# Shift products turned round at their old place, and the matrix-memory layer's data prepared earlier, in a float32 stack of three transformer blocks

## What was changed

- Shift products: instead of weights as the stationary operand and two columns of shift moving (32 matmuls), the two shift columns are stationary and 256 weight columns move (16 matmuls). The result is two rows; ScalarE copies them to `shr` after its third tile, and two small matmuls at the end of the chunk turn them to columns and add the two.
- The norm's sum matmul stands after tile 4 instead of tile 2, but for the very first norm. Three semaphores of n_final become one that counts (left out below).
- Matrix memory: row maxima are written out and the first two loads made ahead of the ml_o weight loads; GpSimd starts its steps before ml_o's first subtraction; the first scores are put inside the last ml_v chunk and their weighting before its drain; the two PSUM pairs change places; the head output comes last in its step of VectorE; the first ml_o chunk waits for one step less.
- Waits moved or halved: first chunks of out and ml_v can start on half of `wl`; the first attention scores wait for one chunk of sb_k instead of two; a transposition of the gated layer comes after half a gate chunk; the modulation products of an up stage (`ada_dve`) come at the end of its body.

```diff
--- before.py
+++ after.py
@@ -107,7 +107,7 @@
         gsc = sb("gsc", [P, KT])
-        shs, wsh = sb("shs", [P, KT, 2], R), sb("wsh", [P, 2])
+        shs, wsh, shr = sb("shs", [P, KT, 2], R), sb("wsh", [P, 2]), sb("shr", [2, 256])
         small = sb("small", [P, 256])
...
@@ -330,6 +332,9 @@
                     a.activation(xh[:, k, :], XN[:, k % 2, :], ACT.Copy).then_inc(xh_done, 1)
+                if k == 2 and name in SHIFTED:
+                    a.wait_ge(sh_mm, 2 * SHIFTED[name] + 1)
+                    a.activation(shr[:, :], aux[0:2, 1, 0:256], ACT.Copy).then_inc(sh_row, 1)
                 if k == 4:
@@ -344,18 +349,24 @@
                 p.wait_ge(gq_acc, KT)
-                p.matmul(aux[:, 2, :], cm("ones"), GQ_ACC, start=True, stop=True).then_inc(s("gq_sum"), 1)
+                p.matmul(aux[:, 2, :], cm("ones"), GQ_ACC, start=True, stop=True).then_inc(f_step, 1)
 
...
             p.wait_ge(sh_lo, SHIFTED[name] + 1)
+            for k in range(KT):
+                for w in (wh, wl):
+                    mm = p.matmul(aux[0:2, 1, 0:256], shs[:, k, :], w[:, slot, k * 256:(k + 1) * 256],
+                                  start=(k == 0 and w is wh), stop=(k == KT - 1 and w is wl),
+                                  skip_group_check=True)
+            mm.then_inc(sh_mm, 1)
+
+        def shift_sum_pe(p, name):
+
+            p.wait_ge(sh_row, SHIFTED[name] + 1)
             for m in range(2):
-                for k in range(KT):
-                    at = k * 256 + m * P
-                    for w in (wh, wl):
-                        mm = p.matmul(aux[:, 1, 2 * m:2 * m + 2], w[:, slot, at:at + P], shs[:, k, :],
-                                      start=(k == 0 and w is wh), stop=(k == KT - 1 and w is wl),
-                                      skip_group_check=True)
+                mm = p.matmul(aux[:, 1, 256 + m:257 + m], shr[:, m * P:(m + 1) * P], cm("ones")[0:2, 0:1],
+                              start=True, stop=True, skip_group_check=True)
             mm.then_inc(sh_mm, 1)
@@ -383,10 +394,12 @@
                     mm.then_inc(mm_done, 1)
-                if k == 2:
+                if k == (2 if c else 4):
                     norm_sum_pe(p, name)
...
                     shift_pe(p, name, slot)
+            if name in SHIFTED:
+                shift_sum_pe(p, name)
 
@@ -404,9 +417,8 @@
                 v.tensor_tensor(both, both, rstd, ALU.mult).then_inc(rn_step, 1)
-                v.wait_ge(sh_mm, q + 1)
-                v.tensor_reduce(wsh[:, :], aux[:, 1, 0:4].rearrange("p (m x) -> p m x", x=2), AX_X, ALU.add
-                                ).then_inc(sh_sum, 1)
+                v.wait_ge(sh_mm, 2 * q + 2)
+                v.tensor_copy(wsh[:, :], aux[:, 1, 256:258]).then_inc(sh_sum, 1)
                 v.wait_ge(rn_step, q + 1)
...
@@ -486,7 +498,11 @@
             def body(c, slot, l):
-                p.wait_ge(lo_done, c + 1)
+                in_halves = stage == "ml_v" and is_static(l) and l == 0
+                if in_halves:
+                    p.wait_ge(half_lo, 4)
+                else:
+                    p.wait_ge(lo_done, c + 1)
                 if stage in UP_N and not (is_static(l) and l < 2):
@@ -507,11 +523,15 @@
                     for tb in range(TB):
+                        if tb == 2 and mid:
+                            mid()
                         if kind == "T":
...
                         for k in range(KT):
+                            if in_halves and tb == 0 and k == KT // 2:
+                                p.wait_ge(lo_done, c + 1)
                             for w, part in passes:
@@ -531,7 +551,10 @@
 
-                p.wait_ge(lo_done, c + 1)
+                if stage == "out":
+                    p.wait_ge(half_lo, 3)
+                else:
+                    p.wait_ge(lo_done, c + 1)
                 p.wait_ge(drained, c - 1)
@@ -540,6 +563,8 @@
                             p.wait_ge(*ready(k))
+                        if stage == "out" and m == 0 and k == KT // 2:
+                            p.wait_ge(lo_done, c + 1)
                         at = k * 256 + m * P if kind == "F" else k * P
@@ -708,8 +733,6 @@
                 f = l + n0
-                if stage in ADA_OF:
-                    ada_dve(v, stage, slot, l)
                 if first:
@@ -727,6 +750,8 @@
                                 zh[:, bass.ds(l, 1), :].bitcast(F), ALU.subtract).then_inc(drained, 1)
+                if stage in ADA_OF:
+                    ada_dve(v, stage, slot, l)
             chunk_loop(v, stage, body)
@@ -875,7 +900,7 @@
                 if u < 2:
-                    p.wait_ge(drained, end_of("sb_k"))
+                    p.wait_ge(drained, C0["sb_k"] + 1)
                 else:
@@ -1138,8 +1163,8 @@
             gate_pe(p, 1, 0)
+            gate_pe(p, 1, 1, 0, 4)
             turn()
-            gate_pe(p, 1, 1, 0, 4)
             scores(0)
@@ -1854,20 +1879,23 @@
         def pv_bank(n):
-            return pairs[:, 2 * (n % 2):2 * (n % 2) + 2, :]
+            return pairs[:, 2 * ((n + 1) % 2):2 * ((n + 1) % 2) + 2, :]
 
...
 
-        def ml_load(sp):
+        def ml_load_out(sp):
 
...
             sp.wait_ge(mx_out, 32)
-            for hf in range(MN // 2):
+
+        def ml_load(sp, first, last):
+
+            for hf in range(first, last):
                 pr, half = hf // 2, hf % 2
@@ -1903,19 +1931,22 @@
 
+        def ml_score_pe(p, n):
+            pr, tb = n // TB, n % TB
+            if n:
+                p.wait_ge(k_s, 2 * n)
+            else:
+                p.wait_ge(m_utc, 2)
+                p.wait_ge(m_silu, 4)
+            for i in range(TB):
+                for j in range(2):
+                    r = 64 * j
+                    mm = p.matmul(MS_PS[:, j, i, :], MQK[r:r + 64, 4 + pr, i * P:(i + 1) * P],
+                                  MQK[r:r + 64, pr, tb * P:(tb + 1) * P], start=True, stop=True,
+                                  skip_group_check=True)
+            mm.then_inc(scored, 1)
+
         def ml_pe(p):
-            def score(n):
-                pr, tb = n // TB, n % TB
-                if n:
-                    p.wait_ge(k_s, 2 * n)
-                for i in range(TB):
-                    for j in range(2):
-                        r = 64 * j
-                        mm = p.matmul(MS_PS[:, j, i, :], MQK[r:r + 64, 4 + pr, i * P:(i + 1) * P],
-                                      MQK[r:r + 64, pr, tb * P:(tb + 1) * P], start=True, stop=True,
-                                      skip_group_check=True)
-                mm.then_inc(scored, 1)
-
             def values(n):
@@ -1929,14 +1960,12 @@
 
-            p.wait_ge(m_utc, 2)
-            p.wait_ge(m_silu, 4)
-            score(0)
-            p.wait_ge(drained, end_of("ml_v"))
             p.wait_ge(m_one, 1)
...
                 if n + 1 < MN:
-                    score(n + 1)
+                    ml_score_pe(p, n + 1)
+                if n < 2:
+                    p.wait_ge(drained, C_V + 3 + n)
                 values(n)
@@ -1983,6 +2012,15 @@
 
+        def ml_weighted_dve(v, n):
+            tb = n % TB
+            v.wait_ge(k_e, n + 1)
+            v.wait_ge(scored, AN + n + 1)
+            for d, i0, i1 in ((0, 0, tb + 1), (1, tb, TB)):
+                e = ME[n % 3][:, :, d + i0:d + i1, :].rearrange("p j b t -> p j (b t)")
+                v.scalar_tensor_tensor(e, aux[:, 0:2, i0 * P:i1 * P], SB_D ** -0.5, e, ALU.mult, ALU.mult
+                                       ).then_inc(k_s, 1)
+
         def ml_dve(v):
@@ -1991,17 +2029,9 @@
 
-            for n in range(MN + 2):
+            for n in range(1, MN + 2):
                 if n < MN:
-                    tb = n % TB
-                    v.wait_ge(k_e, n + 1)
-                    v.wait_ge(scored, AN + n + 1)
-                    for d, i0, i1 in ((0, 0, tb + 1), (1, tb, TB)):
-                        e = ME[n % 3][:, :, d + i0:d + i1, :].rearrange("p j b t -> p j (b t)")
-                        v.scalar_tensor_tensor(e, aux[:, 0:2, i0 * P:i1 * P], SB_D ** -0.5, e, ALU.mult, ALU.mult
-                                               ).then_inc(k_s, 1)
-                    if tb == TB - 1 and n > TB:
-                        head_out(n // TB - 1)
+                    ml_weighted_dve(v, n)
                 if n >= 2:
@@ -2020,6 +2050,8 @@
                     v.reciprocal(M_RC[q % 3], M_DEN[q % 2]).then_inc(k_rc, 1)
+                if n % TB == TB - 1 and TB < n < MN:
+                    head_out(n // TB - 1)
             head_out(ML_H // 2 - 1)
@@ -2091,8 +2123,10 @@
                 if stage == "ml_o":
+                    ml_load_out(sp)
+                    ml_load(sp, 0, 2)
                     chunk_loop(sp, stage, body, hi=2)
-                    ml_load(sp)
+                    ml_load(sp, 2, MN // 2)
                     chunk_loop(sp, stage, body, lo=2)
@@ -2129,10 +2163,17 @@
                                     ).then_inc(lo_done, 1)
-                if stage == "ml_o":
```

(31 more changed lines are left out.)

## The computation

```python
def modulate(h, shift, scale):
    return h * (1.0 + scale[:, None, :]) + shift[:, None, :]

def mlstm_chunkwise(q, k, v, log_i, log_f):
    ...
    def step(carry, inp):
        C, n, m = carry
        qj, kj, vj, ij, fj = inp
        b = jnp.cumsum(fj, axis=-1)
        a = b + m[..., None]
        D = jnp.where(lower, b[..., :, None] - b[..., None, :] + ij[..., None, :], -jnp.inf)
        m_t = jnp.maximum(a, jnp.max(D, axis=-1))
        w_inter = jnp.exp(a - m_t)
        s = jnp.einsum('bhtd,bhsd->bhts', qj, kj) * jnp.exp(D - m_t[..., None])
        num = jnp.einsum('bhts,bhsv->bhtv', s, vj) + w_inter[..., None] * jnp.einsum('bhvd,bhtd->bhtv', C, qj)
        den = jnp.sum(s, axis=-1) + w_inter * jnp.einsum('bhd,bhtd->bht', n, qj)
        h = num / jnp.maximum(jnp.abs(den), jnp.exp(-m_t))[..., None]
        ...

def second_block(x, c, ada_w, ...):
    cond = jax.nn.silu(c)
    for layer in range(DEPTH_2):
        mod = cond @ ada_w[layer] + ada_b[layer]
        sh1, sc1, g1, sh2, sc2, g2 = jnp.split(mod, 6, axis=-1)
        h = modulate(rms_norm_2(x), sh1, sc1)
        # y = pool_attention_mixer(h, ...) in layer 0, mlstm_mixer(h, ...) in layer 1
        x = x + g1[:, None, :] * y
        h = modulate(rms_norm_2(x), sh2, sc2)
        x = x + g2[:, None, :] * swiglu(h, ffn_w1[layer], ffn_w3[layer], ffn_w2[layer])
    return x
```

## Baseline

| what | value |
|---|---|
| time, median of 3 | 1977.65 us (1975.4 to 1978.67) |
| profiled execution: time / span | 1981.39 / 1979.6 us |
| TensorE busy | 1927.2 us (97%) |
| VectorE, ScalarE, GpSimd busy | 46%, 38%, 39% |
| mean granted TensorE clock | 0.985 |
| TensorE waits for L2010 (values' sums) in the matrix memory | 4.1 us in 3 |
| TensorE waits for L725 at the first up stage | 3.8 us |
| TensorE waits for GpSimd's wl: stage out / ml_v | 1.9 / 1.3 us |
| TensorE waits in the first mixing layer: L883 for L598 / L1082 for L1313 | 1.3 / 1.7 us |

### Its profile

One profiled execution on the slowest core, in us unless ns is written; L12 is line 12 of the kernel. 1 busy time (PEld: TensorE's weight loads), 2 busy tenths in 40 slices (PEclk: granted clock), 3 DMA queues, 4 the chain that ended last, 5 costly groups with the idle time before them and its releaser, 6 DMA issues.

```text
span 1979.6 us, 24596 instructions
## 1 busy us (share of the span) xinstructions
PE 1927.2 (97%) x9394; PEld 1574.4 (80%) x9394; DVE 913.4 (46%) x1227; ACT 743.3 (38%) x927; POOL 769.9 (39%) x225
## 2 busy tenths in 40 slices
PE   7999999999999999979999999999999999999999
PEld 5878778778888888845888888888987788888887
DVE  5344533676514644756776226528754271111111
ACT  5344434443322335336432222234266442222221
POOL 2232314444344434200334344344394433434433
PEclk9999999999999999989999999999998999999999
DMA  5221212445435434101455255432321223223223
GB/s 181 79 66 63 67 62 67 167 149 194 147 114 206 179 122 155 68 0 39 161 184 184 88 186 193 146 111 79 107 76 55 85 85 104 74 92 124 85 80 101
DMA packets 46366, 223.91 MB, mean 113 GB/s; under 512 B 4928, under 2 KB 9280, under 8 KB 31696
## 3 DMA queue, kind: packets, MB, share of 16 engines
q1 hardware_dynamic: 33184, 174.85, 25.5%
q10 hardware_dynamic: 13104, 47.98, 6.8%
HBM read 220.68 MB, written 2.13 MB: 113 GB/s over the span
## 4 chain that ended last, share of the span: by engine, by line
PE 55%; issue 34%; POOL 8%; DVE 2%; ACT 1%; DMA 0%; POOLq 0%; ACTq 0%; DVEq 0%; SPq 0%
PE pairs L502 28%; PE pairs L526 11%; POOL wl L2130 8%; PE pairs L545 2%; PE pairs L517 2%; PE pairs L1927 2%; PE pairs L830 2%; PE pairs L484 2%; PE pairs L837 1%; PE aux L1914 1%; PE pairs L377 1%; PE pairs L378 1%; PE pairs L379 1%; PE aux L356 0%; PE aux L895 0%
## 5 line engine op out<-in xcount | busy, mean ns | idle before, releaser
L2130 POOL TENSOR_TENSOR wl<-raw,wh 128x2048 fp32r<-128x2048 f32 (+2 forms) x171 | 704.9, 4122 | 1172.2 <-ACT wh L463 1172.2
L502 PE MATMUL pairs<-xh,wh 128*128 128x512 f32 x1176 | 462.0, 393 | 6.1 <-DVE aux L725 3.8
L502 PE MATMUL pairs<-xh,wl 128*128 128x512 f32 x1176 | 459.5, 391 | 0.0
L502 PE MATMUL pairs<-xl,wh 128*128 128x512 f32 x1176 | 459.2, 390 | 0.0
L463 ACT ACTIVATE wh<-raw 128x2048 fp32r<-128x2048 f32 x171 | 326.7, 1911 | 344.4 <-PE pairs L526 212.9
L502 PEld LDWEIGHTS pairs<-xh,wh 128*128 128x128 f32 x1176 | 222.0, 189 | 55.0 <-DVE aux L725 4.8
L502 PEld LDWEIGHTS pairs<-xh,wl 128*128 128x128 f32 x1176 | 221.8, 189 | 47.0 <-issue 1.2
L502 PEld LDWEIGHTS pairs<-xl,wh 128*128 128x128 f32 x1176 | 221.9, 189 | 46.5
L526 PE MATMUL pairs<-zl,wh 128*128 128x512 f32 x518 | 201.6, 389 | 0.0
L526 PE MATMUL pairs<-zh,wl 128*128 128x512 f32 x518 | 201.6, 389 | 0.0
L526 PE MATMUL pairs<-zh,wh 128*128 128x512 f32 x518 | 201.5, 389 | 0.0
(11 more groups left out here) (318 smaller groups left out, 2992.3 us busy)
## 6 DMA issues: line engine op xcount, KB each, us to landing
raw<-in_w SPq DMA_DIRECT2D x113, 1024.0 KB, 5.0
arena<-in_ada ACTq DMA_DIRECT2D x88, 512.0 KB, 4.2
raw<-in_w SPq DMA_DIRECT2D x48, 704.0 KB, 4.1
raw<-in_w SPq DMA_DIRECT2D x14, 512.0 KB, 3.6
arena<-in_ada SPq DMA_DIRECT2D x8, 512.0 KB, 5.2
arena<-mx_rows SPq DMA_DIRECT2D x16, 256.0 KB, 3.5
h<-in_xT SPq DMA_DIRECT2D x4, 512.0 KB, 8.9
outT<-h SPq DMA_DIRECT2D x8, 256.0 KB, 5.4
```

The costliest lines, as they stand in the source:

```text
L502: mm = p.matmul(pairs[:, 2 * slot + m, :], w[:, slot, at:at + P], src[part][:, k, :], start=(k == 0 and w is wh and part == 0), stop=(k == ...
L2130: g.tensor_tensor(wl[:, slot, 0:w], raw[:, slot, 0:w], wh[:, slot, 0:w].bitcast(F), ALU.subtract).then_inc(lo_done, 1)
```

## Expected

TensorE, busy 97% of the span, was taken as the bound: only its idle time, cheap matmuls and slow-clock stretches could give time back. Savings of 10 + 12 + 6 = 28 us, less 3, made 25 us: 1953 us, range 1942 to 1967.

## Measured

The edit saved 1.4% of the run time.

The changed kernel takes 1947.39 us (median of 4, 1943.69 to 1948.57) against 1978.16 us of the kernel before in the same session; the ratio is 0.9859, 95% interval 0.9839 to 0.9879: 30.8 us less. The profiled span went from 1979.6 to 1946.8 us.

The account below looks back on a forecast made before the run.

Parts of the forecast that it names:

- Shift products: Three shifted norms: shorter matmuls and a kept clock save 3 to 4 us each, almost nothing in n_final; about 10 us.
- Matrix memory: Matrix-memory stage: idle time and slow clock at opening and end, earlier GpSimd steps, later head output; about 12 us saved.
- small waits: Waits in out, ml_v, first mixing layer and first up stage: about 6 us saved with some clock, part taken back.
- The norm sum moves two tiles later: In the shifted norms: the norm sum comes two tiles (2.7 us) later, counted against the gain.
- early GpSimd start: Matrix memory: GpSimd starting before its 4.6 us weight subtraction lifts the middle's pace to TensorE's; part of about 12 us.
- 3 us taken off for x tiles: New waits on x tiles five to seven, which had little slack, take 3 us off the gain.
- The rival that ended at 1985 us: Shifted norms: TensorE idles 3 to 4 us each, clock falls, ml_o subtraction adds 4.6 us; near 1985 us, slower 0.03.

## Review

### Why the prediction was right in its result, and where its steps failed

The forecast was 1953 us (1942 to 1967), 25 us less, with faster at 0.93; the measured time is 1947.4 us, 30.8 us less. Main cause: TensorE was busy for nearly the whole span before, and the change took away idle time and short matmuls on it and, with them, most of the places where its clock fell. The two halves can be estimated. In 20 runs of the kernel before, time goes with the mean granted clock: 1981.6 us at 0.985, 1971.6 at 0.990, 1967.9 at 0.993, a line with 1.8 us for each 0.001. Their median is 1977 us at 0.987 to 0.988. Carried on to the 0.995 of the changed kernel (beyond the 0.993 that was seen) the line gives 1963 us. So about 14 us of the gain is clock and about 16 us is work and waits that are gone. The traces fit this: TensorE's idle time fell by 11.8 us, and the shift products, at full clock, take 1.2 us less in each of four norms. Put back one at a time, the three groups cost 5.0 us (shift products, 1952.3 us), 8.4 us (matrix memory, 1955.7 us) and 9.9 us (small waits, 1957.2 us), 23.3 us together; what is missing to 30.8 us fits the same cause, since with one group back the mean clock stayed at 0.992 to 0.995 and never came near 0.987. This is argued, as no two groups were put back together. Whether falls in one place make falls in another likelier was not tried. That the total came within 6 us of the forecast is in part luck: the prediction put 10, 12 and 6 us on the three groups, and put back alone they are worth 5.0, 8.4 and 9.9 us.

- **Shift products, forecast about 10 us: size met between the traces, reason half right.** The prediction put 3 to 4 us on each of three norms and almost nothing on n_final (the norm that ends the first block), about 2 us of each for shorter matmuls and 2 us for the clock. The four norms with a shift went from 116.2 to 105.8 us, 10.3 us less: 1.8 us in n_final, 2.2, 2.6 and 3.7 us in the others. The run of products went to 1.9 us, from 4.1 us where the clock fell inside it and from 3.6 us elsewhere. But the 1.7 to 2.2 us saved in that run do not reach the end. With the two-column form put back, one norm happened to keep its full clock, and it was only 0.5 us longer than the turned one (26.30 against 25.76 us): the new turn of the result (0.5 us) and a second chunk that is 0.6 us longer take the rest. The three norms in which the clock fell were 1.8, 2.0 and 2.6 us longer, and in the kernel before the norm that here kept its clock took 29.48 us with the clock fallen, 3.2 us more than these 26.30 with the same instructions. The value of turning the products round is thus mostly the clock: 32 matmuls of 256 columns, 3.8 us long, kept 1.00 in all four norms, and 32 of two columns, 3.6 us long at full clock, lost it in all four norms of the kernel before and in three of four with the old form put back, with TensorE never idle. (The 32 matmuls of 256 columns are those of the changed kernel with its 16 products done twice over, which took 1952.0 us, 4.7 us more.) The prediction counted the clock at 2 us per norm, which is about right (1.3 to 3.2 us), and the matmul time at 2 us, which is four times too much.
- **"The norm sum moves two tiles later": false.** The condition was read the wrong way round. Only the very first norm's sum moved, and there it is a gain that the prediction did not count: TensorE's wait for the sum of squares falls from 2.3 to 0.5 us, the stretch from a clock of 0.94 to 1.00, and the norm from 29.6 to 27.0 us. In n_final the prediction expected almost nothing, for its longer chain of statistics. That chain is real, and TensorE waits 1.5 us there for the copied row; the norm still gained 1.8 us, or 1.0 us in a second profiled execution, in which the clock fell behind that wait.
- **Matrix memory, forecast 12 us: nearly right in size (10.8 us between the traces, 8.4 us put back), wrong in one of its reasons.** The early GpSimd start was to lift the pace of the steps to TensorE's. It does not: the steps follow each other at 3.79 us before and after, GpSimd is busy 37.2 of 38 us in the middle, and with GpSimd's and the loads' order alone put back the time is 1947.7 instead of 1947.3 us. The early start ends in a wait of 3.9 us for TensorE before the fourth step, and TensorE's own steps are 3.74 us apart where it catches up, so that at most 0.05 us a step was to be won. What counts lies on TensorE: 3.4 us at the opening, where scores and weighting are done before ml_v ends; 3.2 us at the three head outputs, now behind the sums (waits of 4.1 us became 0.6 us); and at the end 1.8 us, or 4.4 us in the kernel before, where the clock had fallen to 0.66.
- **Small waits, forecast 6 us: too small, 9.9 us measured.** The scores (1.4), the gated layer (1.5), out (2.1) and ml_v (1.6) gave back their whole wait, and 2.3 us of 3.8 went at the first up stage. The prediction took something off for a later norm sum that does not exist, and left out the first norm.
- **3 us taken off for x tiles: about right.** In the shifted norms that wait, the second chunk takes 11.5 to 11.8 us instead of the 10.9 us of a run without waits: 2.5 us over the four norms.
- The rival that ended at 1985 us (TensorE idle for 3 to 4 us at each norm with a shift, the clock falling each time) did not come about, but a small part of it is real. TensorE waits for the copied row in n_final alone, 1.5 us, and in three of five traces with the new products the clock fell behind that wait; the changed kernel's n_final then took 29.4 instead of 28.6 us. Around the other three norms the clock stayed at 1.00 each time. How the rival's parts add up to 1985 us was not written out.

The Trainium skill ("TensorE: Matmul & The Clock Gate", What's actually happening) says that the clock follows how busy the array has been lately; the traces agree in that the clock fell behind idle TensorE at the edges of the matrix memory (0.81 and 0.66 before) and is 1.00 there now. They also show it falling while TensorE had no idle time, with the runs of two-column matmuls.

### What to carry to other kernels

On an engine that is busy 97% of the span, look at the granted clock of each stretch as well as at the waits: here nearly half of the gain, by estimate, came back through it, and two runs of the same kernel can differ by 14 us by it alone. Avoid runs of matmuls with a handful of moving columns between full ones; swap the operands, so that the small one is stationary. And before an engine is started earlier, look at what it will wait for next and at the other engine's own pace: here a wait for a free buffer took the head start back, and TensorE's steps were as long as GpSimd's to 0.05 us.

### What the runs showed of the hardware that was not expected

- A run of 32 two-column matmuls at 0.112 us from start to start, with no idle time, can bring the clock from 2.4 to 1.2 GHz, and did so in seven cases of eight (two kernels, four norms each), in three of them before the run was over; 32 matmuls of 256 columns did not in any of four. The loads differ too: 128 stationary columns in the one, two in the other.
- The same kernel, with the same 1.5 us of idle TensorE, kept its clock behind it in one profiled execution (1.00) and lost it in another (0.79 over 8 us).
- A load of two stationary columns takes 0.08 us and one of 128 columns 0.19 us. The Trainium skill ("TensorE: Matmul & The Clock Gate", LDWEIGHTS (loading the stationary operand)) says that the time goes with the columns and not with the rows; the traces agree in direction, but 64 times fewer columns are only 2.3 times faster.
- A VectorE instruction on 128 x 8 elements takes as long as the GpSimd subtraction beside it, in the changed kernel:

```profile
1584.17 4.57 DVE L441 TENSOR_TENSOR shs<-mod,shs 128x8 fp32r<-128x8 f32 x1 [0.69 <-ACT shs L306]
...
1584.12 4.59 POOL L2164 TENSOR_TENSOR wl<-raw,wh 128x2048 fp32r<-128x2048 f32 x1 [6.26 <-ACT wh L475]
```

The Trainium skill ("GPSIMD Engine Reference", 1. Specifications) says that GpSimd shares its SBUF interfaces with VectorE, with contention where VectorE reads two SBUF inputs. The trace agrees: this instruction has two, and its 4.57 us end with the subtraction. It took 4.56 to 4.59 us in all four norms with a shift, before and after, beside such a subtraction each time; another VectorE TENSOR_TENSOR of 128 x 8 elements (`gsc`), with no GpSimd instruction beside it, took 0.17 us.
